# Attention scores of a decoder block: two heads as 128 query rows in three split products, the halo queries in column groups, and the decay by a scan

## The chip, the cores and the metric

The kernel runs on all 8 cores of one Trainium2 chip. The metric is device time in microseconds (us), the time of the slowest core. A core has a matrix engine (TensorE, PE in the profile; PEld is its weight load), a vector engine (VectorE, DVE), a scalar engine (ScalarE, ACT), GpSimd (POOL) and a queue engine (SyncE, SP) that issues most of the transfers.

## What is computed

One layer: a recurrent mixer and a forgetting-attention mixer in parallel, merged by gates, then a gated MLP with a short convolution; 512 positions, width 1024, everything in float32. The change touches the attention scores:

```python
F = jnp.cumsum(log_f, axis=1).transpose(0, 2, 1)        # log_f = log_sigmoid(fl + b_fgate), 8 heads
qh = (q * (Dh ** -0.5)).transpose(0, 2, 1, 3)
...
s = jnp.einsum('bhqd,bhkd->bhqk', qh[:, :, q0:q1], kh[:, :, :q1])
s = s + F[:, :, q0:q1, None] - F[:, :, None, :q1]
s = jnp.where(mask, s, -jnp.inf)
p = jax.nn.softmax(s, axis=-1)
outs.append(jnp.einsum('bhqk,bhkd->bhqd', p.astype(vh.dtype), vh[:, :, :q1]))
```

## The kernel before

Each core owns 64 positions (`OWN`) and computes 2 more ahead of them (`HALO`), so 66 queries (`Q`) for each of 8 heads (`H`); keys are the whole window of 512 positions (`T`), in 4 blocks of 128 (`NB`). The width of 1024 is 8 tiles of 128 (`KD`). Keys are never formed: for each head the queries are first multiplied by the transposed key weights (panels `qw`, 16 of them, into the tile `qw`), and the scores are `qw` against the normalised input `h_t`.

The order of TensorE's work is one written list, `panel_order()`. A panel is one PSUM bank's worth of results; the bank is the panel's number in the list modulo 8, and `free_bank` makes TensorE wait until the panel 8 places earlier has been drained. The letter beside a panel says who drains it, A for ScalarE and D for VectorE; the drains of each letter are counted by one semaphore (`act_drained`, `dve_drained`) in list order.

The panels around the change are: `fl_rows`, `fl` and `decay_sum` (the forget gate, its sum over positions); `qw`; `s_t` (the scores with keys in rows, 4 heads wide, 8 panels of 8 products 128x264); `s` (those scores transposed, one head of 66 rows by 512 columns); `mg_own`, `mg_halo` (the merge gates, 8 chunks of weights, two of them behind each of the first four `s_t`; for each chunk 4 products of 64 columns, L1522, and 4 of 32, L1528), `mg` and `mg_edge` (these turned); `p_t` (the softmax transposed); `pr` (the recurrent branch projected); `bcast` (a row of the modulation spread over the partitions); `pv` (the softmax against the natural-order input `x_nat`, 8 panels for heads 0 to 3 and 8 for heads 4 to 7); `o` (value weights).

VectorE also computes most of the conditioning: `ada_sum(i)` for i from 0 to 23 multiplies and adds four 512-wide rows of a 1 MB block of `w_ada`. GpSimd loads block i into one of two buffers (`ADA_RING = 2`), as soon as `ada_sum(i - 2)` has ended. Two blocks fill one accumulator, which TensorE sums over the partitions in a panel `ada` and VectorE drains by `ada_bias`:

```python
if i >= ADA_RING:
    pool.wait_ge(ada_part, 4 * (i - ADA_RING) + 4)
pool.dma_start(ada_w[i % ADA_RING]..., ada2_in[i]).then_inc(ada_loaded[i % ADA_RING], 16)
```

The other weights are streamed by SyncE in chunks of 1 MB through a ring of 9 buffers (16 late in the program), in the order of `STREAM`; a chunk is issued when the chunk that had its buffer has been read. The 2 MB of `x_nat` are issued among the `gr` chunks.

Of the kernel before, what the change touches and what calls it, by code (L numbers as in the profile page):

```python
# [31 lines left out]
CORES = 8  # L32
# [6 lines left out]
W = 96  # L39
# [64 lines left out]
def panel_order():  # L104
# [7 lines left out]
    for t in range(NR):  # L112
# [9 lines left out]
        if t == 2:  # L122
            o += [("decay_sum", 0, "D")]
# [78 lines left out]
def build_program():  # L202
# [9 lines left out]
    mask_in = dram("mask", [Q, T])  # L212
# [9 lines left out]
    with ctx:  # L222
# [53 lines left out]
        own_used = own_kb  # L276
        assert own_kb <= 102
# [22 lines left out]
        mg_rows = [at(f"mg_rows{n}", 60.25 + 2 * n, [P, T]) for n in range(3)]  # L300
# [17 lines left out]
        pair = at("pair", 129.25, [P, P])
# [16 lines left out]
        fl2, decay = (cols(NB * H).rearrange("p (b h) -> p b h", b=NB) for _ in range(2))  # L335
        decay_q, nmx, row_sum, row_rec = (cols(H, Q) for _ in range(4))
# [13 lines left out]
        vec_loaded, fgate_loaded, lru_loaded = sem("vec_loaded"), sem("fgate_loaded"), sem("lru_loaded")  # L350
        mask_loaded, own_loaded, nat_loaded = sem("mask_loaded"), sem("own_loaded"), sem("nat_loaded")
# [73 lines left out]
        def _(sp):  # L425
# [3 lines left out]
            for n, (name, c) in enumerate(STREAM):  # L429
# [1288 lines left out]
```

## Time and profile before

| | us |
|---|---|
| median of 3 runs (lowest, highest) | 438.71 (438.44, 438.9) |
| the profiled execution, its own time | 437.33 |
| its span on the slowest core, core 4 | 435.5 |
| spans of the 8 cores | 431.1 to 435.5 |
| TensorE busy | 412.0 (95%) |
| VectorE, ScalarE, GpSimd busy | 211.4, 132.8, 22.3 |
| moved by DMA | 123.3 MB, 283 GB/s over the span |

The span runs from the first to the last instruction of the slowest core; the time has about 2 us more around it. Busy TensorE means that a product is in flight, not that it is at its peak. A float32 product appears as two records. The clock column is the share of TensorE's full clock (2.4 GHz) that was granted in a stretch; 0.50 is its lower level, 1.2 GHz.

### The profile page before, as it was taken

The numbers are of one execution on the slowest core, as the hardware profiler recorded it, in microseconds if no ns is written. First come the engines' busy times: TensorE is split into PE (matmuls) and PEld (weight loads), VectorE is DVE, ScalarE is ACT, GpSimd is POOL, SyncE is SP. The second block draws the span as 40 slices with busy tenths as digits, with TensorE's granted clock in tenths as the row PEclk, the third lists the DMA queues.
The fourth block names the chain that finished last, engine by engine and source line by source line (L and its number), as shares of the span: only waits on it lengthen the run. The fifth ranks groups of instructions, "written<-read, shape, count | busy, mean of one in ns | idle before, by whom it ended". The sixth has DMA issues, their size and how long they took to land.

```text
span 435.5 us, 6809 instructions; the slowest of 8 cores (431.1 to 435.5 us)
## 1 busy us (share of the span) xinstructions
PE 412.0 (95%) x2348; PEld 259.5 (60%) x2348; DVE 211.4 (49%) x451; ACT 132.8 (30%) x224; POOL 22.3 (5%) x77
## 2 busy tenths in 40 slices
PE   1889999999999999999999999999999999999993
PEld 0334644544459999944489988988989422242330
DVE  0071776889998975344346435656010400028143
ACT  4141546956768841100061012010100300032220
POOL 4201000000000000000000000000000000000000
PEclk9969999999999999999999999999999699999998
DMA  8999999994547989999996665489999999999930
GB/s 227 318 334 334 344 336 344 345 326 174 193 137 255 286 302 313 333 341 344 344 332 232 262 217 172 163 258 294 307 340 340 339 337 342 341 348 317 326 105 24
DMA packets 18270, 123.30 MB, mean 283 GB/s; under 512 B 2035, under 2 KB 2547, under 8 KB 3773
## 3 DMA queue, kind: packets, MB, share of 16 engines
q1 hardware_dynamic: 14781, 97.70, 67.2%
q0 software_dynamic: 3456, 25.17, 17.1%
q8 instruction: 20, 0.33, 0.3%
q14 instruction: 13, 0.11, 0.1%
HBM read 122.60 MB, written 0.26 MB: 282 GB/s over the span
## 4 chain that ended last, share of the span: by engine, by line
PE 91%; DMA 4%; DVE 2%; issue 1%; ACT 1%; SPq 1%; DVEq 0%; ACTq 0%
PE ps L1226 21%; PE ps L1320 17%; PE ps L1563 10%; PE ps L1522 8%; PE ps L1418 7%; PE ps L1449 7%; PE ps L1528 5%; DMA x_t_sb<-x_t 4%; PE ps L1330 4%; PE ps L1406 3%; PE ps L1282 1%; DVE h_t L892 1%; PE ps L1572 1%; PE ps L1297 1%; PE ps L1294 1%; PE ps L1339 1%
## 5 line engine op out<-in xcount | busy, mean ns | idle before, releaser
L850 DVE SCALAR_TENSOR_TENSOR acc<-ada_w,c_pad,acc 128x512 f32<-128x512 f32 x84 | 63.0, 750 | 8.4 <-DVE acc L850 0.5
L1320 PE MATMUL ps<-h_t,w_ring 128*128 128x512 f32 x128 | 56.4, 593 | 0.0
L1320 PEld LDWEIGHTS ps<-h_t,w_ring 128*128 128x128 f32 x128 | 23.9, 190 | 28.2 <-issue 28.2
L1226 PEld LDWEIGHTS ps<-h_t,w_ring 128*128 128x128 f32 x288 | 32.6, 192 | 1.0 <-issue 1.0
L1226 PE MATMUL ps<-h_t,w_ring 128*128 128x96 f32 x288 | 32.8, 275 | 0.0
L1159 DVE TENSOR_SCALAR cv<-gf,vec_sb 128x64 f32<-128x64 f32 x24 | 5.9, 307 | 51.8 <-ACT gf L764 51.8
L1418 PE MATMUL ps<-qw,h_t 128*128 128x264 f32 x128 | 30.1, 389 | 0.0
L1449 PE MATMUL ps<-p_t,x_nat_sb 128*128 128x264 f32 x128 | 28.9, 387 | 0.0
L1418 PEld LDWEIGHTS ps<-qw,h_t 128*128 128x128 f32 x128 | 23.8, 190 | 6.2 <-issue 2.5
L1449 PEld LDWEIGHTS ps<-p_t,x_nat_sb 128*128 128x128 f32 x128 | 24.2, 190 | 4.8 <-issue 0.8
L509 POOL DMA_DIRECT2D ada_w<-w_ada x24 | 13.0, 542 | 263.7 <-DVE acc L850 227.8
L921 DVE SCALAR_TENSOR_TENSOR xc<-xr,vec_sb,xc 128x511 f32<-128x511 f32 (+2 forms) x30 | 22.5, 750 | 3.2
L1268 PE MATMUL ps<-w_ring,c_pad 128*32 128x512 f32 x64 | 11.3, 820 | 9.3 <-DMA w_ring<-w_ada 9.3
L1320 PE MATMUL ps<-x_t_sb,w_ring 128*128 128x512 f32 x32 | 17.0, 694 | 2.2 <-DVE x_t_sb L868 2.2
L1330 PE MATMUL ps<-xc,lru_w 128*128 128x512 f32 x40 | 19.0, 596 | 0.0
L1226 PE MATMUL ps<-yrnn,w_ring 128*128 128x96 f32 x160 | 18.2, 275 | 0.0
L1226 PEld LDWEIGHTS ps<-yrnn,w_ring 128*128 128x128 f32 x160 | 18.1, 192 | 0.1
L1226 PE MATMUL ps<-pv,w_ring 128*128 128x96 f32 x128 | 14.7, 276 | 0.9 <-DVE pv L1060 0.9
L1282 PEld LDWEIGHTS ps<-ones,acc 128*128 128x128 f32 x80 | 10.7, 205 | 8.1 <-issue 8.1
L1522 PE MATMUL ps<-w_ring,h_t 128*64 128x512 f32 x64 | 15.5, 605 | 0.0
L1226 PEld LDWEIGHTS ps<-pv,w_ring 128*128 128x128 f32 x128 | 14.4, 192 | 1.3 <-issue 1.3
L1226 PE MATMUL ps<-yatt,w_ring 128*128 128x96 f32 x128 | 14.5, 275 | 0.7 <-ACT yatt L720 0.7
(235 smaller groups left out, 564.5 us busy)
## 6 DMA issues: line engine op xcount, KB each, us to landing
ada_w<-w_ada POOLq DMA_DIRECT2D x24, 1024.0 KB, 8.1
w_ring<-w_ada SPq DMA_DIRECT2D x8, 1024.0 KB, 15.5
w_ring<-w_mg SPq DMA_DIRECT2D x8, 1024.0 KB, 15.8
w_ring<-w_gf SPq DMA_DIRECT2D x8, 1024.0 KB, 11.0
w_ring<-w_down SPq DMA_DIRECT2D x7, 1024.0 KB, 18.4
w_late<-w_uf SPq DMA_DIRECT2D x6, 1024.0 KB, 11.7
w_ring<-w_uf SPq DMA_DIRECT2D x6, 1024.0 KB, 11.0
w_ring<-w_xr SPq DMA_DIRECT2D x5, 1024.0 KB, 35.6
```

The lines of the kernel that those rows point to most:

```text
L850: ve.scalar_tensor_tensor(a, w[:, j], c_pad[:, k, 0:1], a, ALU.mult, ALU.add).then_inc(ada_part, 1)
L921: ins = ve.scalar_tensor_tensor(y_[:, d:T], x_[:, 0:T - d], tap(d), y_[:, d:T], ALU.mult, ALU.add)
L1226: ins = te.matmul(ps[:, bank, col:col + W], weight(name, tile0 + k), rhs(k), start=k == 0, stop=k == k_tiles - 1)
L1282: ins = te.matmul(ps[:, bank, j:j + W], a[:, P * j:P * j + P], ones[:, 0:W], start=True, stop=True)
L1320: ins = te.matmul(ps[:, bank, :], weight("xr", KD * t + k), rhs(k), start=k == 0, stop=k == KD - 1)
L1330: te.matmul(ps[:, bank, :], lru_w[:, 2 * t + which], xc[t % 3][:, :], start=True, stop=True)\
L1406: ins = te.matmul(ps[:, bank, Q * j:Q * j + W], weight("kt", KD * h + 4 * half + j), tiles_of(streamed["q_t"])(h), start=True, stop=True)
L1418: ins = te.matmul(ps[:, bank, 0:HQ], h_t[:, k, P * kb:P * kb + P], qw[:, k, HQ * half:HQ * half + HQ], start=k == 0, stop=k == KD - 1)
L1449: ins = te.matmul(ps[:, bank, 0:HQ], x_nat[:, kb, P * k:P * k + P], p_t[:, kb, HQ * half:HQ * half + HQ], start=kb == 0, stop=kb == NB - 1)
L1522: ins = te.matmul(ps[HALF * (r % 2):HALF * (r % 2) + OWN, own_banks[r // 2], :], gate_tokens[name](k, HALO, Q), w[:, cols:cols + T], start ...
L1528: ins = te.matmul(ps[TG * g:TG * g + TG, halo_bank, :], gate_tokens[name](k, 0, TG), w[:, T * g:T * g + T], start=c % KD == 0, stop=last)
L1563: ins = te.matmul(ps[HALF * s:HALF * s + OWN, bank, :], tokens(k), w[:, T * (2 * kk + s):T * (2 * kk + s) + T], start=k == 0, stop=k == k_ ...
```

## The change

The scores of the 64 own queries are computed directly with queries in rows. Two heads make one tile of 128 rows (4 tiles, `NT`), against 512 keys. Queries and input are each split into a part rounded to `float32r` and the rest (`qw_hi`, `qw_lo`, `h_hi`, `h_lo`), and each of the 8 tiles of the width gives three products in `float32r` instead of one in float32. ScalarE writes `qw_hi` and `h_hi`, VectorE `qw_lo` and `h_lo`. The two halo queries of 8 heads are 16 columns (`qw_halo`), multiplied in float32 in four column groups (`s_parts`) and added up by a product with `head_sum`. The decay is a scan over positions on VectorE (`cum`), and enters the score banks as a product with a selection matrix (`pick`, `pick_halo`) that opens each bank. The transposing panels `s`, the `s_t` panels and their drains `add_decay` are gone. Softmax runs on 4 tiles of 128 rows and one of 16 instead of 8 of 66. The 8 chunks of `mg` follow each other. `x_nat` is loaded later, and the calls of `ada_sum` and of the panels stand in another order.

```diff
+NT = H // 2
+TILE_ORDER = (0, 1, NT, 2, 3)
...
-            o += [("decay_sum", 0, "D")]
+            o += [("decay_q", 0, "D")]
...
-    o += [("qw", n, "AD"[n % 2]) for n in range(2 * H)]
-    for kb in range(NB):
-        o += [("s_t", kb, "D")]
-    o += [("mg_own", 0, "A"), ("mg_own", 1, "A"), ("mg_halo", 0, "A"), ("ada", 9, "D"), ("s", 0, "D"), ("s", 1, "D"),
-          ("mg", 0, "A"), ("mg", 1, "A"), ("mg_edge", 0, "A"), ("s", 2, "D"), ("s", 3, "D")]
-    o += [("s_t", NB, "D"), ("s_t", NB + 1, "D"), ("p_t", 0, "D"), ("p_t", 1, "D"), ("s_t", NB + 2, "D"),
-          ("pr", 0, "D"), ("s_t", NB + 3, "D"), ("p_t", 2, "D"), ("p_t", 3, "D"), ("pr", 1, "D")]
-    o += [("s", h, "D") for h in range(HH, H)]
+    o += [("qw", n, "D") for n in range(2 * H)]
+    o += [("mg_own", 0, "A"), ("mg_own", 1, "A"), ("mg_halo", 0, "A"), ("s_parts", 0, "A"), ("ada", 9, "D"),
+          ("mg", 0, "A"), ("mg", 1, "A"), ("mg_edge", 0, "A"), ("s", 0, "D"), ("s", 1, "D"), ("s", NT, "D"), ("s", 2, "D"),
+          ("s", 3, "D"), ("pr", 0, "D")]
+    o += [("p_t", t, "D") for t in range(NT + 1)]
+    o += [("pr", 1, "D")]
     o += [("bcast", 0, "D")]
     o += [("pv", n, "AD"[n % 2]) for n in range(KD)]
-    o += [("p_t", h, "D") for h in range(HH, H)]
     o += [("o", 0, "A")]
...
-                if (name, c) == ("gr", 1):
-                    wait_panel(sp, "xr", XR_EARLY - 1)
-                    sp.wait_ge(h_act, KD // 2)
-                    sp.wait_ge(h_dve, KD // 2)
+                if (name, c) == ("pa", 0):
+                    wait_panel(sp, "s", 3)
                     sp.dma_start(x_nat[:, :, :], x_nat_in).then_inc(nat_loaded, 16)
...
-            for i in range(2, ADA_IN_TILES + 8):
+            for i in range(2, ADA_IN_TILES + 2):
+                load_ada(i)
+            pool.wait_ge(hr_done, NR)
+            pool.memset(qw_halo[:, :, HH2:], 0.0).then_inc(halo_cleared, 1)
+            for i in range(ADA_IN_TILES + 2, ADA_IN_TILES + 8):
                 load_ada(i)
...
+            for k in range(0, KD, 2):
+                ae.activation(h_hi[:, k:k + 2], h_t[:, k:k + 2], ACT.Copy).then_inc(hi_done, 1)
...
-            for n in range(0, 2 * H, 2):
+            for n in range(2 * H):
                 b = wait_panel(ae, "qw", n)
...
+                ae.activation(qw_hi[:, 4 * half:4 * half + 4, OWN * h:OWN * h + OWN], three(ps[:, b, 0:4 * Q], 4)[:, :, HALO:Q],
+                              ACT.Copy).then_inc(split_q, 1)
...
+                    step(ve.tensor_tensor_scan(cum[:, :], ev[1][:, :], ev[1][:, :], 0.0, ALU.add, ALU.min))
...
+            for k in range(0, KD, 2):
+                ve.wait_ge(hi_done, k // 2 + 1)
+                ve.tensor_tensor(h_lo[k // 4][:, k % 4:k % 4 + 2], h_t[:, k:k + 2], h_hi[:, k:k + 2].bitcast(F32), ALU.subtract)\
+                    .then_inc(lo_done, 1)
...
-            ada_sum(10)
-            for n in range(1, 2 * H, 2):
+            ve.wait_ge(halo_cleared, 1)
+            for n in range(2 * H):
                 b = wait_panel(ve, "qw", n)
...
+                ve.wait_ge(split_q, n + 1)
+                ve.tensor_copy(qw_halo[:, 4 * half:4 * half + 4, HALO * h:HALO * h + HALO], source[:, :, 0:HALO])
+                ve.tensor_tensor(qw_lo[own], source[:, :, HALO:Q], qw_hi[own].bitcast(F32), ALU.subtract)\
+                    .then_inc(dve_drained, 1)
...
-            for kb in range(NB):
-                add_decay(kb)
-                ada_sum(12 + kb)
+            for i in range(10, 15):
+                ada_sum(i)
             ada_bias(9)
...
+            for t in range(NT + 1):
+                scale_p(t)
+            ada_sum(15)
             branch_rnn(1)
...
-            copy_pv(5)
-            ada_sum(18)
-            copy_pv(7)
-            for h in range(HH, H):
-                scale_p(h)
-            ada_sum(19)
+            for n in range(1, KD, 2):
+                copy_pv(n)
+                ada_sum(16 + n // 2)
...
+            def run_s(t):
+
+                if t == 0:
+                    for tt in range(NT):
+                        rows_t = slice(TG * tt, TG * tt + H)
+                        te.matmul(ps[:, free_bank("s", tt), :], pick[rows_t, :], cum[rows_t, :], start=True, stop=False)
+                    te.matmul(ps[TG:2 * TG, free_bank("s", NT), :], pick_halo[0:H, :], cum[0:H, :], start=True, stop=False)
...
+                for k in range(KD):
+                    te.wait_ge(lo_done, k // 2 + 1)
+                    lo = h_lo[k // 4][:, k % 4]
+                    te.matmul(ps[:, bank, :], qw_lo[:, k, cols], h_hi[:, k], start=False, stop=False)
+                    te.matmul(ps[:, bank, :], qw_hi[:, k, cols], h_hi[:, k], start=False, stop=False)
+                    ins = te.matmul(ps[:, bank, :], qw_hi[:, k, cols], lo, start=False, stop=k == KD - 1)
```

First place, TensorE behind the merge-gate chunks. Before, the panels `ada` 9 (L1282), `s` 0 and 1 (L1430), the turned gates (L1572, L1543), `s` 2 and 3 and the next `s_t` (L1418) stood there:

```order
L1528 MATMUL ps<-w_ring_140,h_t 32x512 x4
L1282 MATMUL ps<-ones,acc_115 128x96 x4
L1430 MATMUL ps<-ident,s_t 66x128 x8
L1572 MATMUL ps<-ident,mg_rows_112 128x128 x4
L1572 MATMUL ps<-ident,mg_rows_113 128x128 x4
L1543 MATMUL ps<-edge_sum,mg_rows_114 128x8 x4
L1430 MATMUL ps<-ident,s_t 66x128 x8
L1418 MATMUL ps<-qw,h_t 128x264 x16
```

Now the same place, with the semaphores that each instruction waits for; L1425 is `s_parts`, L1433 and L1434 the selection products, L1445 to L1447 the three split products of one tile of the width:

```order
L1425 MATMUL ps<-h_t,qw_halo 32x512 [waits dve_drained]
L1425 MATMUL ps<-h_t,qw_halo 32x512 x7
L1301 MATMUL ps<-ones,acc_124 128x96 [waits dve_drained,ada_part]
L1561 MATMUL ps<-edge_sum,mg_rows_123 128x8 [waits dve_drained,act_drained,edge_step]
L1561 MATMUL ps<-edge_sum,mg_rows_123 128x8 x3
L1433 MATMUL ps<-cum,pick 128x512 [waits act_drained] x3
L1433 MATMUL ps<-cum,pick 128x512 [waits dve_drained]
L1434 MATMUL ps<-cum,pick_halo 32x512 [waits act_drained]
L1445 MATMUL ps<-h_hi,qw_lo 128x512 [waits lo_done]
L1446 MATMUL ps<-h_hi,qw_hi 128x512
L1447 MATMUL ps<-h_lo_69,qw_hi 128x512
```

The transposes have gone, and five selection products stand ahead of every score product. The fourth of them opens the bank of `s` 3, panel 81 in the list, which is the bank of panel 73, `ada` 9; it waits for VectorE's drain of that panel.

Second place, VectorE from the last drain of `qw` to the first scores. Before (acc are the accumulators of `ada_sum`, the TENSOR_TENSOR into mod is `ada_bias`):

```order
L1012 COPY qw<-ps 128x4x66 x5
L1021 TENSOR_TENSOR s_t<-ps,small 128x264
L847 TENSOR_SCALAR acc_116<-ada_w_119,c_pad 128x512
L850 SCALAR_TENSOR_TENSOR acc_116<-ada_w_119,c_pad,acc_116 128x512 x3
L1021 TENSOR_TENSOR s_t<-ps,small 128x264
L850 SCALAR_TENSOR_TENSOR acc_116<-ada_w_120,c_pad,acc_116 128x512 x4
L1021 TENSOR_TENSOR s_t<-ps,small 128x264
L847 TENSOR_SCALAR acc_117<-ada_w_119,c_pad 128x512
L850 SCALAR_TENSOR_TENSOR acc_117<-ada_w_119,c_pad,acc_117 128x512 x3
```

Now:

```order
L1054 TENSOR_TENSOR qw_lo<-ps,qw_hi 128x4x64
L879 TENSOR_SCALAR acc_124<-ada_w_128,c_pad 128x512
L882 SCALAR_TENSOR_TENSOR acc_124<-ada_w_128,c_pad,acc_124 128x512 x3
L882 SCALAR_TENSOR_TENSOR acc_124<-ada_w_129,c_pad,acc_124 128x512 x4
L879 TENSOR_SCALAR acc_125<-ada_w_128,c_pad 128x512
L882 SCALAR_TENSOR_TENSOR acc_125<-ada_w_128,c_pad,acc_125 128x512 x3
L882 SCALAR_TENSOR_TENSOR acc_125<-ada_w_129,c_pad,acc_125 128x512 x4
L879 TENSOR_SCALAR acc_126<-ada_w_128,c_pad 128x512
L882 SCALAR_TENSOR_TENSOR acc_126<-ada_w_128,c_pad,acc_126 128x512 x3
L886 TENSOR_TENSOR mod<-ps,vec_sb 128x4
L1065 SCALAR_TENSOR_TENSOR prob_75<-ps,small,mask_sb 128x512
```

Five calls of `ada_sum` (10 to 14) now stand between the last `qw` drain and `ada_bias(9)`; before, 10 and 11 stood among the `qw` drains and 12 to 15 behind one `add_decay` each.

Third place, VectorE in the first half of `pv`. Before (L1060 is `copy_pv` of panels 5 and 7, L1054 `scale_p` of heads 4 to 7):

```order
L1060 TENSOR_SCALAR pv_66<-ps,small,mod 128x264
L847 TENSOR_SCALAR acc_118<-ada_w_119,c_pad 128x512
L850 SCALAR_TENSOR_TENSOR acc_118<-ada_w_119,c_pad,acc_118 128x512 x3
L1060 TENSOR_SCALAR pv_66<-ps,small,mod 128x264
L1054 TENSOR_TENSOR p_t<-ps,small 128x4x66 x4
```

Now (L1098 is `copy_pv`, of panels 1, 3, 5 and 7):

```order
L1098 TENSOR_SCALAR pv_71<-ps,small,mod 128x264
L879 TENSOR_SCALAR acc_124<-ada_w_128,c_pad 128x512
L882 SCALAR_TENSOR_TENSOR acc_124<-ada_w_128,c_pad,acc_124 128x512 x3
L1098 TENSOR_SCALAR pv_71<-ps,small,mod 128x264
L882 SCALAR_TENSOR_TENSOR acc_124<-ada_w_129,c_pad,acc_124 128x512 x4
L1098 TENSOR_SCALAR pv_71<-ps,small,mod 128x264
L879 TENSOR_SCALAR acc_127<-ada_w_128,c_pad 128x512
L882 SCALAR_TENSOR_TENSOR acc_127<-ada_w_128,c_pad,acc_127 128x512 x3
L1098 TENSOR_SCALAR pv_71<-ps,small,mod 128x264
```

Calls 16 and 17 of `ada_sum` now stand among these copies too, with 18 between the copies of panels 5 and 7 as before.

## Rows read from the trace of the kernel before

**Rows 1.** The page, the chain that ended last, by engine.

```profile
PE 91%; DMA 4%; DVE 2%; issue 1%; ACT 1%; SPq 1%; DVEq 0%; ACTq 0%
```

**Rows 2.** Groups by line, TensorE: records, busy us, mean ns of one, idle before.

```profile
L1418 PE MATMUL ps<-qw,h_t 128*128 128x264 f32 x128 | 30.1, 389 | 0.0
L1430 PE MATMUL ps<-ident,s_t 128*66 128x128 f32 x32 | 4.0, 273 | 0.0
```

**Rows 3.** The chain of work in order of time: start us, us, what.

```profile
52.27 6.89 PE ps L1320 x16
...
59.16 1.85 PE ps L1350 x16
...
181.12 3.59 PE ps L1418 x16
184.71 1.87 PE ps L1522 x8
186.58 1.00 PE ps L1528 x8
...
218.90 1.06 PE ps L1282 x8
...
220.83 0.87 PE ps L1572 x8
221.71 0.79 PE ps L1543 x8
...
234.63 8.90 PE ps L1226 x80
...
258.33 1.00 PE ps L1294 x4
...
260.34 14.44 PE ps L1449 x64
...
275.78 7.27 PE ps L1226 x64
...
338.08 0.88 DVE x L1131 x4
```

**Rows 4.** Windows of the span: us, engines' busy time, PEclk, DMA share, GB/s.

```profile
80.99:83.86 2.87, 2.87 (x29) 2.87 (x29) 2.55 (x6) 2.86 (x5) 0.00 (x0) 1.00 0.99 317
190.00:210.00 20.00, 20.00 (x105) 9.08 (x100) 6.43 (x10) 0.00 (x0) 1.06 (x2) 1.00 1.00 347
341.00:347.00 6.00, 6.00 (x28) 2.93 (x29) 3.75 (x14) 2.29 (x9) 0.00 (x0) 0.50 1.03 356
```

**Rows 5.** w_ada loads issued near 171, 176, 188, 236, 247; last: us to landing.

```profile
ada_w<-w_ada POOLq DMA_DIRECT2D x1, 1024.0 KB, 12.6
ada_w<-w_ada POOLq DMA_DIRECT2D x1, 1024.0 KB, 13.6
ada_w<-w_ada POOLq DMA_DIRECT2D x1, 1024.0 KB, 11.8
ada_w<-w_ada POOLq DMA_DIRECT2D x1, 1024.0 KB, 5.1
ada_w<-w_ada POOLq DMA_DIRECT2D x1, 1024.0 KB, 7.5
```

**Rows 6.** Timeline: start us, us, engine line op, [idle before <-releaser].

```profile
77.45 0.69 DVE L931 SCALAR_TENSOR_TENSOR th<-av,th 128x512 f32<-128x512 f32 x1 [1.89 <-ACT th L642]
...
166.94 0.16 DVE L854 TENSOR_TENSOR mod<-ps,vec_sb 128x4 f32<-128x4 f32 x1 [5.66 <-PE ps L1282]
...
168.53 2.46 DVE L850 SCALAR_TENSOR_TENSOR acc<-ada_w,c_pad,acc 128x512 f32<-128x512 f32 x3
...
171.54 0.53 POOL L509 DMA_DIRECT2D ada_w<-w_ada  x1 [13.15 <-DVE acc L850]
...
181.23 0.43 DVE L1012 COPY qw<-ps 128x264 f32<-128x264 f32 x1 [1.35 <-PE ps L1406]
...
298.24 2.00 PE L1226 MATMUL ps<-pv,w_ring 128*128 128x96 f32 x16 [0.92 <-DVE pv L1060]
```

More of the change, by code:

```diff
@@ L248, in build_program @@
         rs_diag, rs1 = at("rs_diag", 54.25, [P, NB, P]), at("rs1", 56.25, [P, T])
-        qw = at("qw", 32.25, [P, KD, H * Q])
+        qw_hi, qw_lo = (at(n, kb, [P, KD, T], F32R) for n, kb in (("qw_hi", 32.25), ("qw_lo", 48.25)))
+        qw_halo = at("qw_halo", 64.25, [P, KD, TG])
+        h_hi = at("h_hi", 16.125, [P, KD, T], F32R)
+        h_lo = [at(f"h_lo{n}", kb, [P, KD // 2, T], F32R) for n, kb in enumerate((66.25, 76.25))]
         pv_flat = [at(f"pv{n}", 32.25 + 8.375 * n, [P, KD * HQ + PAD]) for n in range(2)]
         pv = [a[:, 0:KD * HQ].rearrange("p (k n) -> p k n", k=KD) for a in pv_flat]
-        s_t = at("s_t", 49, [P, NB, H * Q])
         p_t = at("p_t", 57.25, [P, NB, H * Q])
         lru_w = at("lru_w", 66.25, [P, 2 * NR, P])
-        prob = [at(f"prob{n}", 66.25 + 2 * n, [Q, T]) for n in range(4)]
+        prob = [at(f"prob{n}", 2 * n, [P, T]) for n in range(NT)]
+        s_parts = at("s_parts", 8, [P, T])
+        halo = slice(TG, TG + HH2)
+        prob.append(at("prob_halo", 10, [P, T]))
         own_kb = 76.25
@@ L721, in copy_o @@
                     .then_inc(act_drained, 1)
-            for h in range(HH):
-                exps(h)
-            exps(4)
-            exps(5)
-            copy_pv(0)
-            exps(6)
-            exps(7)
-            for n in range(2, KD, 2):
+            for n, t in enumerate(TILE_ORDER):
+                exps(n, t)
+            for n in range(0, KD, 2):
                 copy_pv(n)
@@ L1039, in normalise @@
-            def normalise(h):
-                ve.wait_ge(p_exp, h + 1)
-                step(ve.reciprocal(row_rec[:, h:h + 1], row_sum[:, h:h + 1]))
-                ve.tensor_scalar(prob[h % 4][:, :], prob[h % 4][:, :], row_rec[:, h:h + 1], None, ALU.mult)\
+                h, half = divmod(n, 2)
+                source = three(ps[:, b, 0:4 * Q], 4)
+                own = (slice(0, P), slice(4 * half, 4 * half + 4), slice(OWN * h, OWN * h + OWN))
+                ve.wait_ge(split_q, n + 1)
+                ve.tensor_copy(qw_halo[:, 4 * half:4 * half + 4, HALO * h:HALO * h + HALO], source[:, :, 0:HALO])
@@ L1408, in run_qw, with run_mg_chunks, run_s_parts @@
                 ins.then_inc(panel_done, 1)
-            def run_s_t(n):
-                bank = free_bank("s_t", n)
-                half, kb = divmod(n, NB)
-                if kb == 0:
-                    wait_drained(te, "qw", 2 * HH * (half + 1) - 2)
-                    wait_drained(te, "qw", 2 * HH * (half + 1) - 1)
+            def run_mg_chunks():
+                for c in range(KD):
+                    gate_chunk("mg", c)
+            def run_s_parts(_):
+                bank = free_bank("s_parts", 0)
+                wait_drained(te, "qw", 2 * H - 1)
@@ L1425, in run_s @@
[L1425 to L1438 removed]
+            def run_s(t):
[4 more added lines that the diff above has]
+                    te.matmul(ps[TG:2 * TG, free_bank("s", NT), :], pick_halo[0:H, :], cum[0:H, :], start=True, stop=False)
+                bank = bank_of("s", t)
+                if t == NT:
+                    wait_drained(te, "s_parts", 0)
+                    te.matmul(ps[TG:2 * TG, bank, :], head_sum[:, 0:TG], s_parts[:, :], start=False, stop=True)\
+                        .then_inc(panel_done, 1)
+                    return
+                cols = slice(P * t, P * t + P)
+                for k in range(KD):
[4 more added lines that the diff above has]
+                    ins = te.matmul(ps[:, bank, :], qw_hi[:, k, cols], lo, start=False, stop=k == KD - 1)
+                ins.then_inc(panel_done, 1)
@@ L1439, in run_p_t @@
+            def run_p_t(t):
+                bank = free_bank("p_t", t)
+                te.wait_ge(p_norm, TILE_ORDER.index(t) + 1)
+                r, n = (halo, HH2) if t == NT else (slice(0, P), P)
+                for kb in range(NB):
+                    ins = te.transpose(ps[:, bank, n * kb:n * kb + n], prob[t][r, P * kb:P * kb + P], ident[r, r])
                 ins.then_inc(panel_done, 1)
@@ L1445, in run_pv @@
                 if k == 0:
-                    wait_drained(te, "p_t", HH * half + HH - 1)
+                    wait_drained(te, "p_t", NT)
                     te.wait_ge(nat_loaded, 16)
@@ L1634, in _ @@
                     run_ffn(0)
-                elif name != "uf" and name not in made_inside:
+                elif (name, i) == ("mg_own", 0):
+                    run_mg_chunks()
+                elif name not in made_inside:
                     run[name](i)
@@ L1699 @@
     row_table = np.concatenate([np.asarray(b_ada)[0][5 * D:6 * D], final[:D], final[D:], np.asarray(g_final)]).reshape(8, T)
+    forget_bias = np.tile(np.concatenate([np.asarray(b_fgate)[0], np.zeros(TG - H, np.float32)]), P // TG)[:, None]
     in_maps = []
```

269 lines of the change are left out of this document (124 added, 145 removed).

## The prediction

> **What bounds the kernel now.** First the chain that ended last: 91% of it is TensorE [rows 1]. The chain in order of time shows that from 52 us on TensorE's pieces touch each other right through the stages that change [rows 3], and the groups of products there have no idle time before them [rows 2]. So a product taken away is worth its own length, and a new wait of TensorE costs its own length. Two more views matter. The windows show the transfer engines full from 190 to 210 at 347 GB/s, 3.0 us for a 1 MB block [rows 4]. The transfers show what that does to the blocks of w_ada that GpSimd fetches: 12.6, 13.6 and 11.8 us from issue to landing while weights stream beside them, 7.5 and 5.1 us when the stream pauses [rows 5]. In the present order nobody waits for them, because the calls of ada_sum are spread out.
>
> **The early part.** decay_sum takes the window from 80.99 to 83.86, 2.87 us [rows 4]. In its place stand five products with one column each, three of which wait for the product ahead to complete. Bounds: nothing, and the whole 2.87; the nearest rows are the transposes of s, 4.0 us for 32 records or 0.13 each [rows 2], so ten records are 1.2 us; with the three waits I take 1.7. Gain 1.2 us. The product fl keeps its columns' worth of time, 0.86 us for 512 float32 columns (6.89 us for 8 such products) [rows 3].
> VectorE gets four operations 512 wide and a scan in the fl step, about 0.7 us each and some 3 us with ScalarE's longer Exp and Ln. It stands idle 1.9 us at 77.45 waiting for ScalarE, which covers most of that [rows 6]; without any cover the next convolution is 3 us late. The four subtractions for h_lo, 1024 wide, are 2 x 0.7 us each, so 5 us or so; they fall into the 5.7 us for which VectorE waits ahead of 166.94 [rows 6]. Both cost nothing in the sum, at most 1 us.
>
> **From qw to the scores.** Call Q the end of qw, 181.12 [rows 3]. Before, TensorE then has s_t, merge gates, transposes and so on, and starts pv at 260.34 = Q + 79.2, and o at 275.78 = Q + 94.7 [rows 3]. After:
> - Eight gate chunks, 1.87 + 1.00 us each: 23.0. s_parts is the shape of fl_rows (eight 32-column products over 512): 1.85. ada 9 is 1.06, the turned gates 0.87, the edges 0.79 [rows 3]. TensorE reaches the selection products at Q + 27.5; three are free to go (0.86 each if one after the other), so it is through them by about Q + 30.
> - The fourth opens the bank that ada 9 had, and waits for ada_bias(9). VectorE has that behind five calls of ada_sum. Its own qw work is a small copy and a subtraction per panel, near 0.43 us as the qw copy [rows 6], behind ScalarE's copy; it keeps pace with 0.9 us a panel and ends near Q + 1.1. One ada_sum is a first operation of about 0.5 and three in 2.46: 3.0 us [rows 6]. Blocks 10 and 11 are on chip. Block 12 can only be fetched once ada_sum(10) ends (Q + 4.1; before, GpSimd issued it at 171.54, half a us after that sum [rows 6]), so it issues at Q + 4.6.
> - Is the stream busy then? Chunks of mg, pr and v are issued as mg chunks are read, one per 2.87 us against 3.0 us to move one, with block loads on top: yes, from Q on until well past Q + 40. So a load takes 12 to 13.6 us [rows 5], not 5. Block 12 lands at Q + 17.2, ada_sum(12) ends at Q + 20.2, block 14 issues at Q + 20.7 and, at 12.0, lands at Q + 32.7; ada_sum(14) ends at Q + 35.7; ada_bias(9) and the handover make it Q + 36.0. (Block 13, issued at Q + 7.9, lands at Q + 21.5; its sum is done at Q + 24.7.) TensorE stands still for 6 to 8 us.
> - Then two selection products, 1.7 us; 96 split products; the halo sum 0.86.
> - The price of a split product stands in no row. Ceiling: a float32 product of 512 columns, 0.86 us [rows 3]. Floor: one column a cycle at 2.4 GHz, 0.21 us. A float32 product is two records of 0.43 us, two cycles per column each, four in all; it multiplies both halves of both operands, and the change spells out three of these four by hand. I take a quarter of 0.86: 0.215, 20.6 us for 96. One record of 0.43 each would be 41 us.
> - The clock. The stretch from 341 to 347 stands at 0.50, the lower level, behind a gap of about 1.6 us that starts at 338.08 [rows 3, 4]: 6 us at half speed lose 3.0 us. A gap of 0.92 us at 298.24 [rows 6] shows no such loss. A standstill of 6 to 8 us should bring it: + 3.0 us.
> Scores end at Q + 36.0 + 1.7 + 20.6 + 0.9 + 3.0 = Q + 62.2.
>
> In the Trainium skill, "FP8 and Floating Point Precision", section TensorE Precision Notes, true float32 is four passes through the array and a reduced-precision reading cuts the operand to 22 bits; by it a split product is one pass, 0.21 us, and the sum would be the same within 0.2 us. No row of this trace shows such a product.
>
> In "TensorE: Matmul & The Clock Gate" of the Trainium skill, Part 3, products with few rows that sit in different row groups run at the same time. By it the five selection products are near 1 us and not 4.3; behind the wait that gives 0.8 us, without the wait about 3 us. No row here shows two row groups at once.
>
> **From the scores to o.** pr 0 is 8.9 us [rows 3]: Q + 71.1. Softmax for the last tile needs about 3 us on VectorE and ScalarE and is hidden by pr 0; without that cover it would be on the path. Then p_t, as many transposes as before (four of eight panels took 1.0 us, from the end of pv at 274.78 to o), so 2.0; pr 1, another 8.9; bcast, 2.0 (258.33 to 260.34) [rows 3]: pv starts at Q + 84.0, 4.8 us later than before. x_nat is issued with two pa chunks only after pr 0; pa 0 and x_nat are 3 MB, 9.1 us and about 2 of latency, against 12.9: it just fits, 0 to 2 us in the range, and nothing in the sum.
> pv takes 14.4 us. Before, four p_t panels (1.0 us) hid the copy of pv 7 by VectorE. Now o follows at once. Call T the start of pv. copy_pv(1) is ready at T + 3.6, ada_sum(16) ends at T + 7.2, so block 18 is issued at T + 7.7. From the end of pr 0 the queues hold seven chunks' worth (pa, x_nat, out 0) and block 17, 24 us of transfers, to T + 11.4; block 18 is half in that and lands as the 7.5 us one did [rows 5]: T + 15.2. ada_sum(18) is ahead of copy_pv(7): T + 18.2, copy 0.6: o starts at T + 18.9, where the end of pv and a bare handover would be T + 15.3 and before it was T + 15.4. That is 3.5 us, and a gap of 4.5 us for the clock; since it is shorter I put 2.0 for it (3.0 with two chances in three).
> Behind o 0 the order is as before, and all streamed chunks hang on TensorE's own progress; it moves as a whole.
>
> **Sum.** -1.2 + 4.8 + 3.5 + 2.0 = +9.1 us. The profiled execution took 437.33, so 446.4; the median of the runs shown is 1.4 above it, 438.71, so I predict 447.8.
>
> **Rivals.**
> - *The blocks land sooner.* At 8 us a load ada_bias(9) is done near Q + 27.6 and TensorE never stands there. Then 27.5 + 4.3 + 20.6 + 0.9 puts the scores' end at Q + 53.3 and pv at Q + 75.1, 4.1 us earlier than before. With the gap at o reduced to a block of 5.1 us (T + 16.5) the sum is -1.2 - 4.1 + 1.1 = -4.2: 434.5 on the median, and 431.5 with selection products side by side. That is the other side. It decides from a load of about 9 us downwards. Against it are the three loads in a full stream at 11.8 or more; for it the 7.5, and that x_nat no longer takes 2 MB.
> - *Only the first wait is absent*: -1.2 - 4.1 + 3.5 + 2.0 = +0.2, 438.9.
> - *A split product costs 0.43 us*, like one record: 20.6 us more, 468. For it: the transposes are float32 products in one record that still take two cycles per column (128 columns, 0.13 us) [rows 2].
> - *The change brings no fewer TensorE microseconds at all* would be the 0.86 us price; the three products would then be more than the 30.1 + 4.0 us of s_t and s they replace [rows 2]; I give it nothing of its own.
>
> **Chances.** My forecast (both waits) 0.70, spread 441 to 453: the first wait may be 2 us shorter or longer, each clock loss 0 to 3.5, x_nat 0 to 2. Loads sooner, 431 to 436: 0.15. Only the second wait, 436 to 441: 0.10. Dear products: 0.05. Range 435 to 453, which leaves out the dear products and most of the fastest case. A measurement of this kernel can tell about 0.2%. Faster by more than that: 0.15 and half of the 0.10, with a little of my own case's error, 0.22; within: 0.05; slower: 0.73.
>
> **What would show it.** In the profile after: TensorE idle ahead of L1433, released by VectorE's mod (L886), for 6 to 8 us near 211; the w_ada loads issued near 186, 189 and 202 at 12 us or more; L1445 to L1447 at 0.21 us a record; a clock of 0.50 behind the gap; an idle of about 4.5 us ahead of the first o product, released by VectorE's pv (L1098), behind ada_sum. I am wrong if L1433 has no idle time, if these loads take under 9 us, or if a split product takes 0.43.

## The result, and the profile after

The changed kernel takes **458.57 us** (median of 10 runs; 438.65 for the kernel before beside it, also 10). The ratio is **1.0443, 95% interval 1.0427 to 1.0459**: 4.4% slower. In two of its executions (475 and 499 us) a die ran at a lower granted clock; such executions are left out of the ratio, of the measured times below and of the 458.35 us (9 runs) that these are compared with, but not of the medians that recorded expectations quote. Forecast were 447.8 with a range of 435 to 453. The direction was right, the forecast size less than half of the measured one: +9.1 us in the sum, +20.7 us from profiled execution to profiled execution (437.33 to 458.05). The cores of the profiled run span 447.9 to 456.4 us, and the slowest one, core 0, is read below unless another is named.

The page after, TensorE's busy time, its granted clock in tenths, and the chain that ended last by engine (before: [rows 1]):

```profile
PE 416.4 (91%) x2276; PEld 255.9 (56%) x2276; DVE 215.3 (47%) x456; ACT 138.9 (30%) x231; POOL 23.6 (5%) x80
...
PEclk9979999899999999998599999889999889999998
...
PE 76%; DMA 14%; DVE 5%; issue 2%; ACT 1%; SPq 1%; DVEq 0%; ACTq 0%; POOLq 0%
```

The chain was 91% TensorE and 4% transfers; it is now 76% and 14%. The waits of TensorE, from 5 us on (engine, line, what released it: us in total, times, longest):

```profile
PE ps L1287 <- DMA w_ring<-w_ada: 10.2, 3, 8.1
PE ps L1433 <- DVE mod L886: 7.8, 1, 7.8
PE ps L1245 <- DVE pv L1098: 6.1, 2, 5.1
PE ps L1641 <- ACT sq_rows L831: 2.6, 1, 2.6
PE ps L1467 <- DMA x_nat_sb<-x_nat: 2.2, 1, 2.2
PE ps L1339 <- DVE x_t_sb L900: 2.2, 1, 2.2
```

The second and fifth are new, and so is 5.1 of the third: the kernel before had one wait of 0.9 there. The rest was there before. Now in the order of the program, TensorE's timeline (start us, us, engine line op, in brackets the idle time ahead and what ended it). First decay_q, which stands where decay_sum took 2.87 us [rows 4]:

```profile
81.28 0.22 PE L1384 MATMUL ps<-ones,cum_halo 8*32 8x1 f32 x2
81.42 0.38 PE L1389 MATMUL ps<-ones,cum_q 8*128 8x1 f32 x2
81.95 0.35 PE L1389 MATMUL ps<-ones,cum_q 8*128 8x1 f32 x2
...
83.23 8.83 PE L1339 MATMUL ps<-h_t,w_ring 128*128 128x512 f32 x16
```

The five tiny products and the three waits between them hold TensorE from 81.28 to 83.23, 1.95 us, and the eight products behind them (16 records) take 8.83 us. On cores 3, 5 and 6 they take 8.83 too, on cores 1, 2, 4 and 7 the same 16 records take 7.13.

Then the selection products and the first split products:

```profile
209.72 1.13 PE L1433 MATMUL ps<-cum,pick 8*128 8x512 f32 x6
...
218.64 2.04 PE L1433 MATMUL ps<-cum,pick 8*128 8x512 f32 x2 [7.79 <-DVE mod L886]
220.61 1.91 PE L1434 MATMUL ps<-cum,pick_halo 8*32 8x512 f32 x2
222.45 0.80 PE L1445 MATMUL ps<-h_hi,qw_lo 128*128 128x512 f32 x1
223.05 0.63 PE L1446 MATMUL ps<-h_hi,qw_hi 128*128 128x512 f32 x1
...
228.28 0.40 PE L1447 MATMUL ps<-h_lo,qw_hi 128*128 128x512 f32 x1
...
248.22 9.07 PE L1245 MATMUL ps<-yrnn,w_ring 128*128 128x96 f32 x80
```

Three selection products go through at once; the fourth stands 7.8 us for VectorE's mod, the bias of ada 9. Behind that wait everything runs at half speed: each of the two selection products takes about twice its time (1.97 us from its start to the next one, where it is 0.97 for the halo one in r1 below), and from 223.05 a split product comes every 0.43 us. From 228.28 on one comes every 0.228 us. The windows show the clock with it (from:to, length, busy of PE, PEld, DVE, ACT, POOL, granted clock, DMA share, GB/s):

```profile
218.70:228.20 9.50, 9.50 (x18) 5.13 (x19) 0.07 (x1) 0.00 (x0) 0.53 (x1) 0.52 1.00 336
228.30:247.30 19.00, 19.00 (x81) 14.67 (x80) 7.57 (x14) 7.32 (x18) 0.00 (x0) 1.00 0.23 90
257.40:272.50 15.10, 13.10 (x108) 11.12 (x105) 7.02 (x12) 0.00 (x0) 1.25 (x5) 0.99 0.86 273
```

0.52 is close to the lower level, 1.2 GHz; 1.00 is 2.4 GHz. The second line also shows the transfer engines at 90 GB/s for 19 us, with nothing to fetch: x_nat and the pa chunks hang behind pr 0. Why the bias was late stands in VectorE's timeline:

```profile
184.00 5.89 DVE L882 SCALAR_TENSOR_TENSOR acc<-ada_w,c_pad,acc 128x512 f32<-128x512 f32 x7
199.97 0.49 DVE L879 TENSOR_SCALAR acc<-ada_w,c_pad 128x512 f32<-128x512 f32 x1 [10.08 <-DMA ada_w<-w_ada]
...
205.21 3.32 DVE L882 SCALAR_TENSOR_TENSOR acc<-ada_w,c_pad,acc 128x512 f32<-128x512 f32 x4 [2.18 <-DMA ada_w<-w_ada]
215.37 0.48 DVE L879 TENSOR_SCALAR acc<-ada_w,c_pad 128x512 f32<-128x512 f32 x1 [6.85 <-DMA ada_w<-w_ada]
...
218.34 0.15 DVE L886 TENSOR_TENSOR mod<-ps,vec_sb 128x4 f32<-128x4 f32 x1
```

It waits for blocks 12, 13 and 14 one after the other. Their loads (issues at 187, 190 and 204), KB each and us from issue to landing:

```profile
ada_w<-w_ada POOLq DMA_DIRECT2D x1, 1024.0 KB, 12.8
ada_w<-w_ada POOLq DMA_DIRECT2D x1, 1024.0 KB, 14.6
ada_w<-w_ada POOLq DMA_DIRECT2D x1, 1024.0 KB, 11.6
```

Last, from the scores to o:

```profile
272.71 15.95 PE L1467 MATMUL ps<-p_t,x_nat_sb 128*128 128x264 f32 x64 [2.21 <-DMA x_nat_sb<-x_nat]
293.81 10.11 PE L1245 MATMUL ps<-pv,w_ring 128*128 128x96 f32 x64 [5.15 <-DVE pv L1098]
```

```profile
285.34 0.55 DVE L1098 TENSOR_SCALAR pv<-ps,small,mod 128x264 f32<-128x264 f32 x1
290.04 0.48 DVE L879 TENSOR_SCALAR acc<-ada_w,c_pad 128x512 f32<-128x512 f32 x1 [4.15 <-DMA ada_w<-w_ada]
290.62 2.46 DVE L882 SCALAR_TENSOR_TENSOR acc<-ada_w,c_pad,acc 128x512 f32<-128x512 f32 x3
293.00 0.55 DVE L1098 TENSOR_SCALAR pv<-ps,small,mod 128x264 f32<-128x264 f32 x1
```

pv 0 waits 2.2 us for x_nat (14.8 us from issue to landing; of the other cores 3, 5 and 6 wait 1.6 to 2.2 us with landings of 14.2 to 14.8, while on 1, 2, 4 and 7 it landed in 10.6 to 11.5 and nobody waits), and o 0 waits 5.15 us for the copy of pv 7, which stands behind the sum of block 18, which waited for its load (4.2 to 7.5 us over the eight cores). Both pieces run slower behind their wait: pv 15.95 us for 14.44 [rows 3], o 10.11 for 7.27 [rows 3]. From o 0 on there is no further loss.

### The profile page after: what moved, and what is told of

Its sections match the earlier page's. It is cut to its first block, busy times and chain, and to the rows that moved or that the text cites. A ratio compares the mean times of both kernels' runs of the same rounds, so it can differ in the third digit from the quotient of the medians.

```text
span 456.4 us, 6706 instructions; the slowest of 8 cores (447.9 to 456.4 us)
## 1 busy us (share of the span) xinstructions
PE 416.4 (91%) x2276; PEld 255.9 (56%) x2276; DVE 215.3 (47%) x456; ACT 138.9 (30%) x231; POOL 23.6 (5%) x80
## 4 chain that ended last, share of the span: by engine, by line
PE 76%; DMA 14%; DVE 5%; issue 2%; ACT 1%; SPq 1%; DVEq 0%; ACTq 0%; POOLq 0%
PE ps L1245 19%; PE ps L1339 16%; PE ps L1581 9%; DMA ada_w<-w_ada 7%; PE ps L1540 5%; PE ps L1467 4%; DMA x_t_sb<-x_t 4%; PE ps L1349 4%; DMA x_nat_sb<-x_nat 3%; PE ps L1411 3%; PE ps L1546 3%; DVE acc L882 2%; PE ps L1445 2%; PE ps L1446 2%; PE ps L1447 2%
## 5 line engine op out<-in xcount | busy, mean ns | idle before, releaser
L1339 PE MATMUL ps<-h_t,w_ring 128*128 128x512 f32 x128 | 58.1, 608 | 0.0
L1467 PE MATMUL ps<-p_t,x_nat_sb 128*128 128x264 f32 x128 | 30.4, 400 | 2.2 <-DMA x_nat_sb<-x_nat 2.2
L1467 PEld LDWEIGHTS ps<-p_t,x_nat_sb 128*128 128x128 f32 x128 | 25.2, 199 | 7.5 <-issue 3.1
L1245 PE MATMUL ps<-pv,w_ring 128*128 128x96 f32 x128 | 17.5, 306 | 6.1 <-DVE pv L1098 6.1
L1245 PEld LDWEIGHTS ps<-pv,w_ring 128*128 128x128 f32 x128 | 17.2, 222 | 6.8 <-issue 6.8
L1287 PE MATMUL ps<-w_ring,c_pad 128*32 128x512 f32 x64 | 10.9, 799 | 10.2 <-DMA w_ring<-w_ada 10.2
L752 ACT ACTIVATE pv<-ps,mod,small 128x264 f32<-128x264 f32 x8 | 4.6, 570 | 44.6 <-PE ps L1467 44.6
L879 DVE TENSOR_SCALAR acc<-ada_w,c_pad 128x512 f32<-128x512 f32 x12 | 5.8, 480 | 21.1 <-DMA ada_w<-w_ada 21.1
L1540 PE MATMUL ps<-w_ring,h 128*64 128x512 f32 x64 | 15.1, 594 | 0.0
## 6 DMA issues: line engine op xcount, KB each, us to landing
w_ring<-w_mg SPq DMA_DIRECT2D x8, 1024.0 KB, 12.8
w_ring<-w_uf SPq DMA_DIRECT2D x6, 1024.0 KB, 10.4
```

What stands on the lines that cost most here:

```text
L1245: ins = te.matmul(ps[:, bank, col:col + W], weight(name, tile0 + k), rhs(k), start=k == 0, stop=k == k_tiles - 1)
L1287: ins = te.matmul(ps[TG * j:TG * j + TG, bank, :], c_pad[:, 4 * half + j, :], w_ring[slot_of(CHUNK_NO["ada1", 2 * n + half])[0]][:, T * j: ...
L1339: ins = te.matmul(ps[:, bank, :], weight("xr", KD * t + k), rhs(k), start=k == 0, stop=k == KD - 1)
L1467: ins = te.matmul(ps[:, bank, 0:HQ], x_nat[:, kb, P * k:P * k + P], p_t[:, kb, HQ * half:HQ * half + HQ], start=kb == 0, stop=kb == NB - 1)
L1540: ins = te.matmul(ps[HALF * (r % 2):HALF * (r % 2) + OWN, own_banks[r // 2], :], gate_tokens[name](k, HALO, Q), w[:, cols:cols + T], start ...
```

## The experiments

Two theories. **W**: the 20 us are waits, and the clock that falls behind them; mend the order and they come back. **P**: the new products themselves cost more than they replace. Between them **L**: what mending one wait brings is lost again at the next. Three moves, each for one new wait (shortened here):

```diff
 bias (VectorE)                       x_nat (queue of SP)                copies (VectorE)
-for i in range(10, 15): ada_sum(i)  -if (name, c) == ("pa", 0):        -for n in range(1, KD, 2):
+for i in range(10, 12): ada_sum(i)  +if (name, c) == ("v", 3):         -    copy_pv(n); ada_sum(16 + n // 2)
 ada_bias(9); gs2                         wait_panel(sp, "s", 3)        +copy_pv(1); ada_sum(16); copy_pv(3); ada_sum(17)
+for i in range(12, 15): ada_sum(i)       dma x_nat                     +copy_pv(5); copy_pv(7); ada_sum(18); ada_sum(19)
```

**The first set.**

> VectorE drains the panel ada 9 right after ada_sum(11), ahead of ada_sum(12) to (14); nothing else is changed. Theory W (the excess over the kernel before is three waits, each with a stretch at the lower clock behind it): the 7.8 us ahead of the fourth selection product and some 5 us of slow clock behind it go; the scores end about 52 us after the end of qw instead of 66; time 444 to 447. Theory L (the time lost here is given back later: the stage after the scores is limited by transfers, which do not come sooner): the wait for x_nat or for block 18 grows by most of what is gained, time 450 to 457. Theory P (the products of the changed scores themselves cost the time): the wait goes, the section from qw to pr 0 still takes over 60 us, time above 450.

> x_nat is issued when the last score panel is done, ahead of the wait of the pa chunks for pr 0, about 9 us earlier than in the changed kernel; nothing else is changed. Theory W: the 2.2 us idle ahead of pv and the 1.6 us of slow clock in it go, and block 18 of w_ada has less beside it; time 453 to 456. Theory L: the same 2 MB meet other transfers, pv starts no earlier, time 457 to 459. Theory P: at most 2 us, 456 to 458.

> VectorE copies pv 5 and pv 7 ahead of ada_sum(18); nothing else is changed. Theory W: the idle of 5.2 us ahead of o becomes 0.9 us and the 2.8 us of slow clock in the first o go; time 451 to 453. Theory L: ada_sum(18) and (19) are now late for a later copy or for bcast 1, time 455 to 458. Theory P: 4 us of idle go and nothing more, 454 to 455.

> The three edits together: ada 9 drained early, x_nat issued at the end of the scores, the copies of pv ahead of ada_sum(18). Theory W: 14 + 4 + 7 us go, time 432 to 436, faster than the kernel before. Theory L: gains overlap or are given back, 440 to 450. Theory P: the section of the scores keeps the time above 440.

Of this set (kernel before 480.5 in the median) only the spans of the cores that ran as usual can be compared: kernel before 432 to 438, bias moved 434.5 to 444.5, x_nat moved 449 to 453 (one execution), copies moved 439 to 452, all three 428.5 to 439.5. For the changed kernel on the other chip they were 445 to 457.5 (nine executions). That speaks for W, and it can price no single move. Bias and all three follow again; x_nat and the copies are priced below only on top of the bias, and not alone.

**Second set, another chip.** The kernel before stood at 438.41 (12 runs).

> The changed kernel with one move: VectorE adds up the bias of the modulation's panel ada 9 right after the eleventh block, so that nothing of blocks 12 to 14 stands ahead of the mod columns that free the bank. (Run again beside the kernel before on undisturbed cores.) Theory W (the time is in the waits and in the clock that falls during them): no wait of 7.8 us at the fourth selection product, no half clock under the first split products, scores done about Q+53 in place of Q+66, but x_nat and block 18 still late: about 12 us back from 458.6, 444 to 448. Theory L (what the wait costs is given back later anyway by the late x_nat): under 5 us back, 453 to 458. Theory P (the split products themselves are what costs): no more than 2 us back, 456 to 459.

Measured: **446.48** (3 runs; 447.37 over all five), ratio 1.0179 [1.0149, 1.0209], 11.9 us back, for a move that adds and removes no instruction. TensorE in it, slowest core (5); the selection products now follow with no wait, the split products at 0.228 us from the first on, and the wait ahead of o 0 is still there, longer:

```profile
209.54 1.14 PE L1435 MATMUL ps<-cum,pick 8*128 8x512 f32 x8
210.62 1.04 PE L1436 MATMUL ps<-cum,pick_halo 8*32 8x512 f32 x2
211.59 0.50 PE L1447 MATMUL ps<-h_hi,qw_lo 128*128 128x512 f32 x1
211.92 0.39 PE L1448 MATMUL ps<-h_hi,qw_hi 128*128 128x512 f32 x1
...
259.51 14.48 PE L1469 MATMUL ps<-p_t,x_nat_sb 128*128 128x264 f32 x64 [2.40 <-DMA x_nat_sb<-x_nat]
281.66 10.56 PE L1247 MATMUL ps<-pv,w_ring 128*128 128x96 f32 x64 [7.67 <-DVE pv L1098]
```

From the first selection product to pr 0 it is 25.3 us (209.54 to 234.83, where pr 0 starts) in place of 38.5 (209.72 to 248.22): the wait of 7.8 and 5.4 us more, nearly all of it the half speed. 2.5 us of that go again ahead of o 0 on the slowest core (5.15 to 7.67); over the eight cores the mean of that wait goes from 5.9 to 7.0. So L is right in its mechanism and small in size.

> r1 with x_nat issued behind v 3 as well, so that of r4's three moves only the copies ahead of blocks 18 and 19 are missing. r1 stood at 447.4 and r4 at 439.0, 8.4 us for two moves. Theory W: each wait has its own price; x_nat late costs what it adds between pr 0's end and pv's start (2.5 us idle at the profile's row and more on other cores), block 18 late the wait of 5.2 us ahead of o 0 and 2.8 us at the lower clock: 443 to 445 here. Rival (one wait covers the other: with x_nat early, pv runs early and block 18 is then as much later ahead of o): no gain until both are moved, 446 to 448.

Measured, third set (kernel before 438.38, 13 runs): **441.74**, ratio 1.0065 [1.0041, 1.0089]. Below both expectations, and the rival (no gain from one alone) is out. On top of the bias, x_nat early is worth 4.7 us: no core waits for x_nat, pv takes 14.51 on all eight, and the wait ahead of o 0 falls as well:

```profile
277.59 10.11 PE L1247 MATMUL ps<-pv,w_ring 128*128 128x96 f32 x64 [5.00 <-DVE pv L1098]
```

(4.0 to 5.1 us over the eight cores, where r1 had 5.4 to 7.7.) The load of block 18 takes 7.5 us on core 0 here and 10.2 in r1, issued 8.0 us behind the start of pv in both: the 2 MB of x_nat had delayed it too, which I had not put down to it.

> All three moves together: bias of ada 9 after block 11; x_nat issued behind v 3 (right after panel s 3 by its wait) and not behind pa's first chunk; copies of pv 5 and 7 ahead of the sums of blocks 18 and 19. Theory W: no long wait of TensorE is left between 180 and 280 us, scores to pv start 8 us shorter than after; 432 to 436 against 438.7 before. Theory P: the product count is what costs, still above 445.

 

Measured: **438.91** (8 runs), ratio 1.0005 [0.9991, 1.0019], so the kernel before's time. 19.4 us of the 19.7 lost have come back with 96 split products in place; P cannot explain the loss. It is 3 us above the expectation. The slowest core (0) shows one reason: o 0 follows at once, and a late block (21) now stands ahead of o 1, behind which the clock falls. The other is the panel behind decay_q, at 8.83 us on seven of the eight cores.

```profile
272.58 7.36 PE L1250 MATMUL ps<-pv,w_ring 128*128 128x96 f32 x64 [0.92 <-DVE pv L1098]
...
299.04 10.38 PE L1250 MATMUL ps<-pv,w_ring 128*128 128x96 f32 x64 [4.83 <-DVE pv L1098]
```

```profile
294.51 3.32 DVE L882 SCALAR_TENSOR_TENSOR acc<-ada_w,c_pad,acc 128x512 f32<-128x512 f32 x4 [3.95 <-DMA ada_w<-w_ada]
297.74 1.01 DVE L1098 TENSOR_SCALAR pv<-ps,small,mod 128x264 f32<-128x264 f32 x2
```

Two more moves follow from that:

```diff
 run_decay_q                                                    VectorE, second half
-for t in range(NT):                                           -sum 20 behind copy 9, sum 21 behind copy 11, copies 13, 15
-    te.wait_ge(quadrant_done, t)   # t > 0                     +sum 20 behind copy 9, copies 11, 13, 15, sum 21
-    te.matmul(ps[:, bank, t:t+1], cum_q[rows_t, :], ones[rows_t, 0:1], ...)
+te.matmul(ps[:, bank, 0:NT], cum_q[:, :], quad_of, ...)       # quad_of: column t is 1 in row group t
```

> r4 with the decay columns by one product, but without the later sum of block 21. f1 stood 6.1 us below r4 for both. By the rows of the slowest cores: the x16 panel behind decay_q 8.83 to 7.11 and decay_q itself 1.87 to 0.38, 3.2 us; the wait ahead of o 1 4.8 to 0.9 us and the clock behind it, 3 to 4 us. So 435 to 437 here. Rival (slowest of eight cores: the core that waits longest ahead of o 1 sets the time anyway): 438 to 439.

Measured: **435.72** (4 runs), ratio 0.9930 [0.9907, 0.9953]: 3.2 us below r4, as the rows said.

> r4 with two further moves: the decay columns of all four tiles by ONE product with an indicator of the four row groups (in place of four products with a wait each), and VectorE's copies of pv 11, 13 and 15 ahead of the sum of block 21. If short waits between tiny products are what lowered the clock at about 81 us, decay_q takes under 1 us, the x16 panel behind it is back from 8.8 to 6.9 us, and with the wait ahead of o 1 gone (1 to 4 us, by core) the kernel takes 429 to 432. If the clock falls there for the tiny products' own sake or for the waits that stand ahead of them, the panel behind stays at 8 to 9 us and only the second part counts: 431 to 434.

Measured: **432.86** (4 runs), ratio **0.9860 [0.9830, 0.9890]**, 1.4% faster than the kernel before. That is 0.9 us above the expected 429 to 432. Cores 0 (the slowest) and 1 lose 1.6 us to a half clock under their first split products, for which I had put nothing. Its rows at both places (core 0):

```profile
80.92 0.22 PE L1396 MATMUL ps<-ones,cum_halo 8*32 8x1 f32 x2
81.07 0.38 PE L1398 MATMUL ps<-small,cum_q 128*128 128x4 f32 x2
81.32 7.11 PE L1351 MATMUL ps<-h_t,w_ring 128*128 128x512 f32 x16
...
270.84 7.36 PE L1257 MATMUL ps<-pv,w_ring 128*128 128x96 f32 x64 [0.92 <-DVE pv L1104]
...
293.38 7.36 PE L1257 MATMUL ps<-pv,w_ring 128*128 128x96 f32 x64 [0.92 <-DVE pv L1104]
```

decay_q is through in 0.4 us, the 16 records behind it take 7.11 us on every one of the eight cores, and no wait ahead of a piece of attention is over 1 us.

**Layout or split?**

> f1 with the 96 split products of the scores replaced by 32 plain float32 products on the same tiles (the high parts then hold the full values; VectorE and ScalarE do the same work as in f1). It parts the gain of the layout (two heads as 128 rows) from that of the split. By the rows: 96 x 0.228 = 21.9 us against 32 x 0.86 = 27.5 us, so 5.6 us more than f1: 435 to 438, which would be about the kernel before. If a float32 product cost no more than three split ones, it would equal f1.

437.25 (one execution). Once more:

> f3 once more (f1 with 32 plain float32 products in place of the 96 split ones), for a comparison on undisturbed cores. 4.4 to 5.6 us above f1's 432.9, so 437 to 438.5: the kernel before's time within 0.3%. If the three split products cost as much as the plain one, 433.

Measured: **437.59** (8 runs), ratio 0.9983 [0.9966, 0.9999], 4.7 us above f1, which was measured on another chip (the kernel before stood at 438.38 and 438.41). The groups of the scores, plain (core 4) and split (f1, core 0; records overlap, so busy times of the three lines don't add up to the stretch):

```profile
L1453 PE MATMUL ps<-h_hi,qw_hi 128*128 128x512 f32 x64 | 28.0, 595 | 0.0
```

```profile
L1454 PE MATMUL ps<-h_hi,qw_hi 128*128 128x512 f32 x32 | 13.3, 415 | 0.0
L1453 PE MATMUL ps<-h_hi,qw_lo 128*128 128x512 f32 x32 | 13.2, 414 | 0.0
L1455 PE MATMUL ps<-h_lo,qw_hi 128*128 128x512 f32 x32 | 13.1, 410 | 0.0
```

A plain product is 28.0 / 32 = 0.875 us in two records; three split ones are 3 x 0.228 = 0.68. With the new waits mended, everything in the change but the split is worth 0.2%, and the split makes the rest of the 1.4%. That 0.2% is layout, scan and order together, and no run parts them; nor was the kernel before run with an order mended in the same way.

The ladder, each step's move and time: changed 458.4; bias 446.5; x_nat 441.7; copies 438.9; decay_q in one product 435.7; sum of block 21 later 432.9; split taken out again 437.6. The steps between sets differ by the chip as well; the kernel before was 438.65, 438.41 and 438.38 in them.

## Why the prediction missed

The two waits and the lower clock behind them came as forecast, and this was no luck: r1 and r4 take them away one by one. The steps that failed are two terms that the prediction put at nothing, the clock behind decay_q (1) and x_nat (4), and three that it sized too small, the split product, the clock behind the first wait (3) and the second wait with its clock (5). None of the three signs that it named for being wrong appeared; but the clock behind the first wait, 4.8 us, and x_nat, 2.5 us, went beyond the 3.5 and the 2 that its range allowed them. Q is the end of qw (182.45 on core 0), T the start of pv.

1. **decay_sum to decay_q, forecast -1.2, measured +0.9.** Q is 1.3 us later than before, 0.4 of it from this core's start (the piece at 52.27 in [rows 3] begins at 52.66). The products cost 1.95 us and not 1.7. The step that failed is that nothing was put for the clock: the panel behind them took 8.83 us in place of 7.1 on four of eight cores, the slowest four of this execution (455.3 to 456.4 against 447.9 to 450.6), which are also the four that wait for x_nat; part of that distance is this wait. With one product in place of four, no core shows it (f1, g2, g3). With the later start 2.5 us of miss.
2. **The wait for ada 9: right.** Forecast Q + 36.0 for its end, measured Q + 36.2. The chain of blocks 12 and 14 took 12.8 and 11.6 us where 12.6 and 12.0 were put. r1 shows by removal that this wait and the clock behind it were the largest part.
3. **The scores behind it, forecast 26.2 us, measured 29.6: mis-sized.** At full speed the same stretch is 24.8 us (two selection products of 0.97, 96 x 0.228, the halo sum 0.98) and not 23.2; 1.3 us of that is a split product at 0.228 for 0.215. The lower clock took 4.8 us for 3.0: the two selection products and twelve split products at twice their time. The 3.0 came from the window 341 to 347 of [rows 4], behind a gap of 1.6 us; this gap was 7.8. The "dear" rival's 0.43 us did show in the trace, as the price of the lower clock and not of the product.
4. **x_nat "just fits", nothing in the sum: failed on this core.** I counted 3 MB in 12.9 us. The window behind pr 0 shows 273 GB/s for 15.1 us, that is 4.1 MB: the second pa chunk and block 17 share the engines with it. It landed after 14.8 us and pv began 15.4 us behind pr 0, 2.5 later than put. On four of the eight cores it did just fit, but the slowest core counts. g1 shows the price by removal in the kernel with the bias moved, 4.7 us, part of it through block 18.
5. **The wait ahead of o 0, forecast T + 18.9, measured T + 21.1; clock 2.0, measured 2.8.** The mechanism was right, and so was the load of block 18 (7.7 us for 7.5). It went out at T + 9.4 and not T + 7.7, since pv itself ran 1.5 us slower behind its own wait: the clock behind the wait for x_nat was put at nothing with that wait. 3.0 us together.
6. **Everything behind o 0 unchanged: right.**

The misses, 2.5 + 0.2 + 3.4 + 2.5 + 3.0, make the 11.6 us between +9.1 and +20.7. All have one sign: the clock behind each wait, and the traffic beside x_nat, took more than I had put.

"Loads sooner" fell: the loads issued between 187 and 219 took 11.6 to 14.6 us. Its sum, 434.5 or 431.5 with the selection products side by side, has r4 as its nearest counterpart, since a bias that does not wait for blocks 12 to 14 is the same as blocks that are there; r4 took 438.9, the clock behind decay_q and the wait ahead of o 1 being absent from that sum. That f1's 432.9 lies between the two is in part luck.

The three free selection products took 1.13 us together and all four 1.14 in r1, where the halo one alone took 1.04. The rule of "TensorE: Matmul & The Clock Gate" in the Trainium skill, Part 3, is that products with few rows in different row groups run at the same time, and these rows agree. The 0.8 us that the prediction drew from it behind the wait did not come: the fourth and the halo one, in row groups 3 and 0, went one after the other (218.64 and 220.61), and so did the halo one behind all four in r1 (209.54 and 210.62). A split product took 0.228 us; from "FP8 and Floating Point Precision" in the Trainium skill, section TensorE Precision Notes, the prediction had the estimate of one pass, 0.21.

## What to carry to other kernels

When a change takes work away from an engine that bounds the kernel, or moves it behind, list what stood between each slow load and its reader: the reader comes sooner, and the load does not. Then price a wait with what follows it: here 7.8 us of standing and 5.4 us of mostly half clock behind it cost 11.9 us of kernel. Before a change that loses is given up, move the copies and sums that the bounding engine waits for ahead of those that only wait for loads, issue a late load in a pause of the stream, and make one product of several that wait for each other; together this was worth 5.6% here and turned 4.4% slower into 1.4% faster.

## What the runs showed of the hardware

- A wait of 7.8 us was followed by 9.5 us at a granted clock of 0.52, with TensorE busy throughout. Waits of 5.4 to 7.7 us ahead of o 0 (r1, eight cores) made o 9.1 to 10.6 us long; behind waits of 2.4 to 4.8 ahead of o 1 (r4, seven cores) it took 7.36 on two of them and 9.0 to 10.4 on five; waits of 0.92 left it at 7.36 on all (o 0 in r4 and f1). 7.36 is full speed. The length of the wait alone does not decide it: waits of 1.40 and 1.48 us ahead of pv on cores 1 and 2 of r1 were followed by a pv of 16.16 and of 14.48.
- The clock also fell with almost no idle time: four one-column products with waits between them, about 2 us in all, cost the panel behind them 1.7 us on four of eight cores (on six in r1, six in g1, seven in r4), while with one product in their place none of 24 did (f1, g2, g3). In f1 the split products behind the selection products, with no wait between them, run at 0.43 us from 209.4 to 212.4 on core 0 at a granted clock of 0.50; core 1 has the same, and one core each of r1, g1, r4 and g2. Which cores it hits differs from run to run, no run here shows why, and the slowest of eight counts.
- Moving only x_nat's issue, by some 9 us, changed its time to landing from 10.2 to 15.0 us over the eight cores (r1) to 8.1 to 10.7 (g1): in g1 it went out in the stretch in which r1 moved 87 GB/s (core 4, 228 to 245; 204 GB/s in g1).
